# Loads and set-up matmuls of the first two tiles in another order, in an eight-core encoder trunk

### Which function is being tuned?

```python
h = _rmsnorm(x, norm_g)
a, g_a, u, v, g_b, r_a, r_b = split(h @ w_in)
pa = pool_mix(a, prev_15_rows, pos0)          # trailing means, windows 2/4/8/16 on four channel groups
y_a = (silu(g_a) * (pa @ w_pool) * pool_scale) @ w_a
z = w_s @ layernorm(v) + b_s                  # 128 positions at a time, block-causal mask
y_b = (silu(g_b) * u * z) @ w_b
x = x + (sigmoid(r_a) * y_a + sigmoid(r_b) * y_b) @ w_o
y = _rmsnorm(x, final_g)
```

### What was edited?

x of t0 and t1 is loaded through SP's and ACT's queues in turn instead of SP's alone; the halo rows, the row of b_s and the constants go through ACT's queue, near the front. The first block of `Win` (C_V) waits until the constants (`identf`) have landed, and the blocks that were issued with the first two sub-tiles (third block on) start with the third one. The squares and the scaling of the halo rows come before the first gate matmuls. The matmul at L631 comes after the first transposes, and `setup_spatial`, `spread_tails` and the issue of the later weights move from ahead of `stage_B` into it, to just before the first `z_group`.

```diff
-        def load_x_sub(t, s, after=()):
+        def load_x_sub(t, s, after=(), eng="sp"):
...
-            dma("sp", xr[k][:, :], src, list(after), [("x", k)], "x%d" % k, "loadx")
+            dma(eng, xr[k][:, :], src, list(after), [("x", k)], "x%d" % k, "loadx")
...
-        def load_block(W, src, key, i, after=()):
+        def load_block(W, src, key, i, after=(), gate=()):
             sizes = W.shape[2] * W.shape[3]
-            dma("pool", W[:, i, :, :].rearrange("p k n -> p (k n)"), src[i, :, 0:sizes], [],
+            dma("pool", W[:, i, :, :].rearrange("p k n -> p (k n)"), src[i, :, 0:sizes], list(gate),
                 [(key, i)] + list(after), "w", key)
...
             S.add("pe", lambda e: e.matmul(out=bank[:, :], lhsT=ones[0:1, :], rhs=row0,
                                            start=True, stop=True), ["row0", "ones"], [bk])
-            S.add("dve", lambda e: e.tensor_copy(out=B2.rearrange("p g i -> p (g i)"), in_=bank[:, :]), [bk], ["B2"])
+            return lambda: S.add("dve", lambda e: e.tensor_copy(out=B2.rearrange("p g i -> p (g i)"),
+                                                                in_=bank[:, :]), [bk], ["B2"])
...
         dma("act", grow, ng_d[:, :], [], ["grow"] + kmg[4:8], "c")
         x0 = [load_x_sub(t0, 0)]
-        load_win(C_V)
+        dma("act", row0, bs_d[:, :], [], ["row0"], "c")
+        dma("act", pack[:, 0:P + 13], pack_d[:, :], [], ["identf", "cols"], "c")
+        x0.append(load_x_sub(t0, 1, (), "act"))
+        kx["s1"] = (Wof[:, 0:1024], "wo_x")
+        kx["h"] = (Wof[:, 1024:2048], "wo_h")
+        dma("act", kx["h"][0][0:H, :], xh_d[:, :], [], ["wo_h"], "c", "loadxh")
+        load_win(C_V, ["identf"])
         load_win(C_V + 256)
-        dma("act", pack[:, 0:P + 13], pack_d[:, :], [], ["identf", "cols"], "c")
...
-        x0 += [load_x_sub(t0, s) for s in range(1, 4)]
+        x0.append(load_x_sub(t0, 2))
+        x0.append(load_x_sub(t0, 3, (), "act"))
         xsk = [load_x_sub(t1, 0)]
-        kx["s1"] = (Wof[:, 0:1024], "wo_x")
-        kx["h"] = (Wof[:, 1024:2048], "wo_h")
-        dma("sp", kx["s1"][0], xs_d[P:2 * P, :], [], ["wo_x"], "c", "loadx")
-        dma("sp", row0, bs_d[:, :], [], ["row0"], "c")
+        dma("act", kx["s1"][0], xs_d[P:2 * P, :], [], ["wo_x"], "c", "loadx")
         load_spatial("sp")
         load_spatial_s("sp")
-        dma("sp", kx["h"][0][0:H, :], xh_d[:, :], [], ["wo_h"], "c", "loadxh")
         load_tails()
...
         def start_square(i):
             pk = prep_square(xk[i])
-            load_weights(1)
+            load_weights(1 if i > 1 else 0)
             return pk
...
+        cb = spread_bs()
         pk = start_square(0)
...
         c = start_xpose(0, prep_scale(pk))
+        cb()
...
         c = start_xpose(5, xi)
+        xih = prep_scale(prep_square("h", H))
         eb0 = gb_mm(t0, 0)
...
         load_weights(1)
-        ch = transpose_pe(prep_scale(prep_square("h", H)), hTh[:, :, :], "hTh", H)
-        ch()
+        transpose_pe(xih, hTh[:, :, :], "hTh", H)()
...
-        load_weights(2)
-        spread_bs()
-        setup_spatial()
-        spread_tails()
+        load_weights(4)
         make_invc()
-        load_weights(len(order))
-        v_rows_out(t1)
-        for h in range(2):
-            load_block(Wo, wo_d, "Wo", h, kwo[h])
+
+        def set_up():
+            setup_spatial()
+            spread_tails()
+            load_weights(len(order))
+            v_rows_out(t1)
+            for h in range(2):
+                load_block(Wo, wo_d, "Wo", h, kwo[h])
...
-        def stage_B(ts, pend, early=()):
+        def stage_B(ts, pend, early=(), before_z=None):
...
                     if len(gbs) == len(ts):
+                        if before_z is not None and g == 1 and t is ts[0]:
+                            before_z()
                         z_group(*gbs.pop(0))
...
-        stage_B([t0, t1], [], early)
+        stage_B([t0, t1], [], early, set_up)
```

More of the change, by code:

```diff
@@ L277, in load_x_sub, with load_win @@
             src = (xs_d if t.sample else xp_d)[t.row0 + s * P:t.row0 + (s + 1) * P, :]
-            dma("sp", xr[k][:, :], src, list(after), [("x", k)], "x%d" % k, "loadx")
+            dma(eng, xr[k][:, :], src, list(after), [("x", k)], "x%d" % k, "loadx")
             return k
-        def load_block(W, src, key, i, after=()):
+        def load_block(W, src, key, i, after=(), gate=()):
             sizes = W.shape[2] * W.shape[3]
-            dma("pool", W[:, i, :, :].rearrange("p k n -> p (k n)"), src[i, :, 0:sizes], [],
+            dma("pool", W[:, i, :, :].rearrange("p k n -> p (k n)"), src[i, :, 0:sizes], list(gate),
                 [(key, i)] + list(after), "w", key)
-        def load_win(c0):
-            load_block(Win, win_d, "Win", c0 // 256)
+        def load_win(c0, gate=()):
+            load_block(Win, win_d, "Win", c0 // 256, (), gate)
         def win_w(kc, c0):
```

### What does the profiler show before the change?

One profiled execution on the slowest core, in us unless ns is written; L12 is line 12 of the kernel. 1 busy time (PEld: TensorE's weight loads), 2 busy tenths in 40 slices (PEclk: granted clock), 3 DMA queues, 4 the chain that ended last, 5 costly groups with the idle time before them and its releaser, 6 DMA issues.

```text
span 839.0 us, 13040 instructions; the slowest of 8 cores (835.6 to 839.0 us)
## 1 busy us (share of the span) xinstructions
PE 803.9 (96%) x4032; PEld 389.4 (46%) x4032; DVE 496.7 (59%) x813; ACT 271.1 (32%) x454; POOL 110.2 (13%) x277
## 2 busy tenths in 40 slices
PE   5779899999999999999999999999999999999996
PEld 3536445844444444444444444444444444444442
DVE  3457734666654675568564765557555756466435
ACT  3232322334232424233333324143423423242322
POOL 2362000221011201020001101020002001110001
PEclk9979999999999999999999999999999999999999
DMA  8959980553013220404022401413040501320202
GB/s 193 191 82 178 170 208 1 89 222 142 1 38 114 100 101 15 137 29 173 1 56 95 170 33 26 126 74 127 5 132 22 196 1 38 113 101 1 102 1 100
DMA packets 50949, 77.74 MB, mean 93 GB/s; under 512 B 33257, under 2 KB 33385, under 8 KB 50626
## 3 DMA queue, kind: packets, MB, share of 16 engines
q1 hardware_dynamic: 46176, 63.07, 23.5%
q0 software_dynamic: 4560, 13.76, 10.2%
q10 hardware_dynamic: 146, 0.08, 0.1%
HBM read 64.82 MB, written 18.50 MB: 99 GB/s over the span
## 4 chain that ended last, share of the span: by engine, by line
PE 78%; DVE 10%; issue 4%; DMA 4%; ACT 1%; SPq 1%; POOL 1%; DVEq 0%; POOLq 0%; ACTq 0%
PE ps L353 62%; PE ps L539 14%; DVE tmp L438 6%; DMA Wo<-xh 4%; SPq L269 1%; DVE pa L445 1%; PE ps L494 1%; DVE fa L463 1%; ACT junk L555 1%; DVE carry L456 1%; DVE xr L551 1%; DVE tmp L427 0%; POOL stats L301 0%; DVEq L106 0%; ACT tmp L426 0%
## 5 line engine op out<-in xcount | busy, mean ns | idle before, releaser
L353 PE MATMUL ps<-hT,Win 128*128 128x512 bf16 (+1 forms) x2304 | 493.0, 368 | 0.0
L353 PEld LDWEIGHTS ps<-hT,Win 128*128 128x128 bf16 x2304 | 224.4, 98 | 237.8 <-issue 1.8
L526 DVE TENSOR_TENSOR tmp<-ps,tmp 128x512 f32<-128x512 f32 (+1 forms) x72 | 47.6, 662 | 141.7 <-PE ps L353 136.8
L299 POOL TENSOR_SCALAR stats<-stats 128x1 f32<-128x1 f32 (+1 forms) x103 | 21.3, 207 | 692.9 <-ACT junk L309 360.7
L539 PE MATMUL ps<-Wo,mg 128*128 128x512 bf16 x512 | 111.8, 379 | 0.0
L518 ACT ACTIVATE tmp<-ps 128x512 f32<-128x512 f32 (+1 forms) x72 | 41.3, 573 | 147.3 <-PE ps L353 136.5
L539 PEld LDWEIGHTS ps<-Wo,mg 128*128 128x128 bf16 x512 | 50.1, 98 | 60.2
L551 DVE TENSOR_TENSOR xr<-ps,xr 128x512 f32<-128x512 f32 x68 | 46.7, 689 | 45.5 <-PE ps L539 41.4
L353 PE MATMUL ps<-fa,Wa 128*128 128x512 bf16 x256 | 66.5, 383 | 0.3 <-DVE fa L463 0.3
L353 PE MATMUL ps<-s_bf,Wb 128*128 128x512 bf16 x256 | 66.2, 381 | 0.0
L438 DVE TENSOR_TENSOR tmp<-tmp 128x512 f32<-128x512 f32 (+9 forms) x90 | 60.2, 669 | 9.8 <-DVE tmp L438 0.5
(11 more groups left out here) (97 smaller groups left out, 509.1 us busy)
## 6 DMA issues: line engine op xcount, KB each, us to landing
xr<-xp SPq DMA_DIRECT2D x64, 512.0 KB, 6.8
yp<-xr SPq DMA_DIRECT2D x32, 512.0 KB, 2.7
Win<-w_in POOLq DMA_DIRECT2D x18, 512.0 KB, 15.8
Wo<-w_o POOLq DMA_DIRECT2D x2, 1024.0 KB, 38.5
xr<-xs SPq DMA_DIRECT2D x3, 512.0 KB, 8.2
Wa<-w_a POOLq DMA_DIRECT2D x4, 256.0 KB, 30.3
Wb<-w_b POOLq DMA_DIRECT2D x4, 256.0 KB, 31.6
ys<-xr SPq DMA_DIRECT2D x2, 512.0 KB, 3.0
```

The source lines that it names most:

```text
L353: ins = e.matmul(out=bank[:, 0:cols_n], lhsT=l, rhs=r, start=(i == 0), stop=(i == n - 1))
L526: S.add("dve", lambda e: e.tensor_tensor(out=sa[:, 0:T], in0=ya[:, 0:T], in1=sa[:, 0:T], op=ALU.mult), [kya, ksa], [ksa])
```

### How long did it take before?

| what | value |
|---|---|
| time, median of 3 runs | 841.17 us (840.46 to 893.07) |
| time of the profiled execution | 840.58 us |
| its span on the slowest core (core 5) | 839.0 us (cores: 835.6 to 839.0) |
| PE busy | 803.9 us, 96% |
| DVE / ACT / POOL busy | 496.7 / 271.1 / 110.2 us |
| chain that ended last, by engine | PE 78%, DVE 10%, issue 4%, DMA 4% |

### What was expected?

The prediction took the start to be bound by the arrival of x, then the halo rows, then the clock. Gains of 6.6 + 4.2 + 3 - 1 = 12.8 us gave 828.4 us, range 823.5 to 835.

### Did it help?

Run time stayed within half a per cent, down by 0.34%.

| | before | after |
|---|---|---|
| time, median of 9 runs | 841.71 us | 838.52 us |
| ratio, 95% interval | | 0.9966 (0.9957 to 0.9976) |
| spans by core, profiled execution | 835.6 to 839.0 us | 834.2 to 837.9 us |

Forecast were 12.8 us, to 828.4 us; measured are 0.34% of 841.7 us, 2.9 us, and the time lies above the range of 823.5 to 835 us.

A forecast was written before the change was run, and what follows sets the result against it.

The forecast's parts named there:

- the start moves the end by nearly as much: Whole kernel: after its first 110 us TensorE is full, so what the start wins or loses moves the end nearly equally.
- The wait of 6.6 us goes: Start, TensorE idle for the halo rows: loading them near the front of another queue removes the wait, 6.6 us.
- So does most of the lost clock: Around the halo-row hole: half of 3.9 us of set-up and 0.22 of the next 10 us return, 4.2 us together.
- "3 us" from x through two queues: Start, arrival of x: two queues give x more of the DMA engines, saving 3 us of 7.5 us waited.
- 1 us for the gate: Start, first v block: the gate on its load costs perhaps 1 us.
- The rival named in the prediction: Gate blocks, issued two sub-tiles later, land late: TensorE waits as long, keeps low clock, loses 2 us more; 843 us.
- The sum itself: Whole change: 6.6 + 4.2 + 3 - 1 = 12.8 us gained; the set-up matmuls themselves stay.

### Why was the prediction wrong?

- **What bounds the end.** The prediction took it that the start moves the end by nearly as much. That held: the kernel after is 2.0 us ahead at its last normalisation and 1.9 us ahead at the first merge (101.50 to 99.59 us, medians of the cores), and 2.9 us faster in time.

- **"The wait of 6.6 us goes": the step that failed.** The chain of waits put TensorE's idle time before the halo rows down to their load, 33.16 us long. With the halo rows alone loaded early in the old kernel, a wait of 5.1 us was left in its place, and the gain was 1.2 us at most (mean span of the cores): POOL came to their statistics only 1.7 us earlier, since it takes its work in order and had a normalisation ahead of them. In the whole change their squares and scaling were moved forward too, and the halo rows were transposed 4.9 us earlier; but then TensorE waited 5.2 us in four pieces (core 2) for the normalisations of the v columns. **These are the main cause of the small gain: the normalisations run in single file, the last four one every 3.3 to 3.4 us, and in each of them VectorE stands 1.6 us for three small instructions on POOL before it applies one and starts the next.** They ran beneath the old wait and came out when it went. With the last four of them overlapped in the kernel after, and nothing else changed, the kernel took 831.05 us instead of 838.52: 7.5 us more came out, and on core 2 TensorE was full from 40 to 60 us. What the overlap would give in the kernel before was not run.

- **"So does most of the lost clock", 4.2 us: not so.** The forecast counted half of 3.9 us of set-up matmuls and 0.22 of the 10 us behind them. The clock was granted in full from 40 to 50 us, but on core 2 it fell to half again within the new wait of 2.88 us, and the 16 matmuls behind it took 3.62 us instead of 1.91. An estimate from the stretches in which TensorE worked at half the clock: they cost 2.6 to 3.8 us by core before (3.8 us on core 5, 46.9 to 54.4 us) and 1.5 to 2.8 us after (2.8 us on core 2, 53.0 to 58.7 us), so about 1 us came back. The moved set-up had a part in what stayed lost: put back ahead of the gate matmuls it filled the waits, the second of the spatial-mixing (z) matmuls followed the first after 5.5 us instead of 7.5, and the time was 837.22 us.

- **"3 us" from x through two queues, less 1 us for the gate: came to nothing.** Up to 34 us TensorE waited 11.0 us before and 10.9 us after for scaled rows, constants and the first v block together, and the first normalisation starts at 27.41 us before and at 27.72 after (medians of the cores). With the start put back as it was, and the rest of the change kept, the kernel took 838.01 us. The gate holds up POOL itself until 9.14 us (core 2), and the first row statistics with it: the first transposes came 3.2 us later (9.85 to 13.09 us) and the first v matmul 6.4 us later (medians). Behind the second sub-tile this was made up for: ACT no longer waited for x, where before it waited 2.0 to 2.7 us for each of the last four sub-tiles (core 5). Without the gate, with x still in two queues, the kernel took 841.71 us, as the second sub-tile landed late. The estimate already knew that the DMA engines were full, and gave no reason why a second queue should add 3 us to that.

- **The rival named in the prediction** (weights that land late) did not come about: TensorE waited for a block of weights once in the first 120 us, 2.4 us for the first v block (core 2), and for none behind it.

- **What the 2.9 us are.** By what is left, and roughly, as it sets mean spans of cores beside times of the slowest core: the early load alone gave 1.2 us at most (838.1 to 836.9 us), the queues and gates brought nothing, the moved set-up cost 1.3 us. The rest, some 3 us, is left for squaring and scaling the halo rows ahead of the last four normalisations and for spreading b_s at the start; these parts were not run alone.

- **The sum itself** was not absurd: 841.2 less 12.8 is 828.4 us, and the kernel with overlapped normalisations reached 831.05. But that kernel got there by a change that the prediction didn't have; the sum counted the idle times of one engine as if nothing else ran beneath them.

### What carries over to other kernels?

A wait's length is not its price: before it is counted as gain, follow each other chain that ends near the same moment (here POOL and VectorE, in program order) and ask when the waiting engine could go on if the named load had landed at once. Where one engine hands a small sum to another and waits for the answer, take the next item's sum first and apply the last one behind it. Here, with the DMA engines full, a second queue for x changed which load landed first and brought no time; and the wait put on POOL's load of the first v block held POOL's row statistics behind it. Ask both of a load before it is moved to another queue or given a gate.

### What did the runs show of the hardware that was not expected?

- The same load came later through another queue: the second sub-tile was squared at 8.2 to 10.6 us by core with x in SP's queue and the v blocks in POOL's, and at 16.1 to 18.1 us in ACT's queue beside both, with the DMA engines full from 10 to 20 us in either case (shares 1.02 and 1.00). That the queues share the engines piece by piece fits, but the traces here show only the landings.
- The clock fell to half in a wait of less than 3 us. In the kernel after TensorE waited 2.88 us ahead of the first z matmul, with 0.6 us idle shortly before (cores 0 to 4: 2.3 us in three pieces); on cores 2, 3, 6 and 7 the clock fell within that wait, on the other four within 1.1 us behind it, and it stayed at half for 3.3 to 6.9 us. With the set-up put back ahead of stage B the wait at that place was 0.9 to 1.5 us, and the clock was full from 50 to 60 us on all eight cores.
